# A limit of six gathers in flight on GpSimd's stream of expert rows

**Trace summary.** The page is one execution under the profiler, slowest core; times in us unless marked ns, Lnnn a source line. Parts: engine busy times, 40 slices in busy tenths (PEclk is TensorE's granted clock), DMA queues, the critical chain, the costliest instruction groups (busy, mean ns, idle before and its releaser), DMA issues.

```text
span 1810.9 us, 16579 instructions
## 1 busy us (share of the span) xinstructions
PE 1110.1 (61%) x5557; PEld 544.0 (30%) x5557; DVE 1030.4 (57%) x2682; ACT 272.6 (15%) x656; POOL 1084.8 (60%) x1180
## 2 busy tenths in 40 slices
PE   9977999897778889953333377433333334433355
PEld 8974444365654755620000011100000000000001
DVE  5577756457565684765667865565665444444420
ACT  3422343221210332210000000000000001000000
POOL 5334356555456545666756766666666666666663
PEclk9988999899778879986665578766555566556557
DMA  7887899999998999999989999999999999999997
GB/s 241 327 308 258 324 338 377 365 341 344 402 345 310 366 345 391 411 389 376 382 333 358 390 364 383 366 372 371 366 370 370 367 370 372 380 368 370 370 369 274
DMA packets 178652, 643.92 MB, mean 356 GB/s; under 512 B 21728, under 2 KB 21736, under 8 KB 178440
## 3 DMA queue, kind: packets, MB, share of 16 engines
q0 software_dynamic: 156672, 570.49, 81.7%
q1 hardware_dynamic: 21320, 70.28, 10.8%
q10 hardware_dynamic: 576, 2.10, 0.3%
HBM read 637.24 MB, written 5.16 MB: 355 GB/s over the span
## 4 chain that ended last, share of the span: by engine, by line
PE 32%; DVE 21%; POOL 17%; another core or an unknown queue 14%; issue 12%; DMA 1%; ACT 1%; SPq 0%; DVEq 0%; POOLq 0%; ACTq 0%
PE pp L763 14%; POOL ring L721 8%; DVE ring L1239 6%; PE y L1056 5%; PE pp L773 4%; POOL w_ring L721 2%; POOL act_T L721 2%; DVE w_ring L1239 2%; POOL C_sample L721 2%; PE pp L842 2%; DVE act_T L1239 2%; DVE C_sample L1239 1%; POOL keys_T L721 1%; PE pp L1013 1%
## 5 line engine op out<-in xcount | busy, mean ns | idle before, releaser
L721 POOL DMA_INDIRECT ring<-in_u_experts,expert_idx x316 | 304.5, 964 | 281.1 <-issue 79.0
L721 POOL DMA_INDIRECT ring<-in_v_experts,expert_idx_by_token x342 | 329.3, 963 | 219.9 <-remote 90.5
L1239 DVE SCALAR_TENSOR_TENSOR ring<-ring,x_normed 128x1024 f32<-128x1024 f32 x316 | 372.9, 1215 | 134.3 <-DMA ring<-in_u_experts,expert_idx 105.5
L1056 PE MATMUL a<-ring,z_columns 128*32 128x512 f32 x660 | 213.3, 956 | 178.9 <-DMA ring<-in_v_experts,expert_idx_by_token 106.6
L763 PE MATMUL pp<-act_T,w_ring 128*128 128x128 f32 (+2 forms) x1216 | 281.7, 393 | 12.7 <-ACT act_T L1920 4.8
L1056 PE MATMUL y<-ring,z_columns 128*32 128x512 f32 x792 | 229.8, 772 | 77.5 <-DMA ring<-in_v_experts,expert_idx_by_token 49.3
L763 PEld LDWEIGHTS pp<-act_T,w_ring 128*128 128x128 f32 x1216 | 191.4, 203 | 103.4 <-issue 94.4
L1056 PE MATMUL a<-w_ring,z_columns 128*32 128x512 f32 x124 | 77.3, 967 | 78.1 <-DMA ring<-in_v_experts,expert_idx_by_token 48.6
L773 PE MATMUL pp<-w_ring,act_T 128*128 128x128 f32 (+1 forms) x832 | 111.1, 294 | 22.0 <-issue 10.7
L1056 PEld LDWEIGHTS a<-ring,z_columns 128*32 128x32 f32 x660 | 36.8, 146 | 271.6 <-issue 270.8
L773 PEld LDWEIGHTS pp<-w_ring,act_T 128*128 128x128 f32 (+1 forms) x832 | 103.6, 189 | 35.5 <-issue 33.4
(11 more groups left out here) (355 smaller groups left out, 1802.5 us busy)
## 6 DMA issues: line engine op xcount, KB each, us to landing
w_ring<-in_w_all SPq DMA_DIRECT2D x100, 512.0 KB
ring<-in_w_all SPq DMA_DIRECT2D x12, 512.0 KB, 9.6
ring<-in_v_experts,expert_idx_by_token POOLq DMA_INDIRECT x342
ring<-in_u_experts,expert_idx POOLq DMA_INDIRECT x316
x_res<-in_x_prompt SPq DMA_DIRECT2D x4, 512.0 KB, 15.7
C_sample<-in_state_C SPq DMA_DIRECT2D x4, 512.0 KB
out_C_s<-C_sample ACTq DMA_DIRECT2D x4, 512.0 KB
out_y_p<-x_res SPq DMA_DIRECT2D x16, 128.0 KB
```

The lines of the kernel that those rows point to most:

```text
L721: pool.indirect_dma_start(out=slot[s], out_offset=None, in_=a["u_experts"] if kind == "u" else a["v_experts"], in_offset=bass.IndirectOffs ...
L1056: ins = pe.matmul(total[low:low + 32, half * 512:(half + 1) * 512], zcols[:, part % 2, lo:lo + 32], rhs, start=False, stop=True, skip_grou ...
L1239: dve.scalar_tensor_tensor(out=slot[s], in0=slot[s], scalar=1.0, in1=xn_now[:, :], op0=ALU.mult, op1=ALU.mult, accum_out=dots[:, part % 4, ...
```

**Timings so far.**

- time, median of 3 runs: 1606.96 us (1605.22 to 1607.81)
- span of the profiled execution: 1810.9 us
- busy in the profile: TensorE, VectorE, GpSimd, ScalarE: 61%, 57%, 60%, 15%
- DMA queue of the gathers: 156,672 packets, 570.49 MB, 81.7% of 16 engines' span
- HBM traffic: 637.24 MB read, 5.16 MB written, 355 GB/s

**Computes.**

```python
def peer_ffn(xn, w_query, keys1, keys2, u_tab, v_tab):        # PEER_HEADS = 8, PEER_TOPK = 16
    ...
        q = (xt @ w_query).reshape(blk, PEER_HEADS, PEER_KEY_DIM).astype(jnp.float32)
        ...
        experts = e1 * N_KEYS + e2                            # 128 experts of 16,384 for each token
        gate = jax.nn.softmax(top_sc, axis=-1)
        u_sel = u_tab[experts]                                # rows of 1024 float32
        act = jax.nn.gelu(jnp.einsum('nd,nhkd->nhk', xt, u_sel).astype(jnp.float32), approximate=False)
        z = (gate * act).astype(xt.dtype)
        return jnp.einsum('nhk,nhkd->nd', z, v_tab[experts])
```

**Patch.** From the seventh gather after the entry `WIDER_AT` on (entry 414 of the plan), GpSimd waits, behind its wait for the slot, until the gather six entries earlier in the plan has landed whole. At most six gathers are then in flight. The order of the gathers, the slots and all other engines' programs stay.

```diff
 LATE_PICKS = [FIRST[2]]
 PLAN = plan_gathers()
+AT_WIDER = PLAN.index(("u", WIDER_AT))
+IN_FLIGHT = 6
...
             parts, parts_v = 0, 0
-            for kind, n in PLAN:
+            for k, (kind, n) in enumerate(PLAN):
                 s, times, before = PLACE[kind, n]
                 t = tile_of(n)
...
                     pool.wait_ge(u_free, before[1] + 1)
                 elif before:
                     pool.wait_ge(v_done, before[1] // 4 * 4 + 4)
+                if k >= AT_WIDER + IN_FLIGHT:
+                    s_then, times_then, _ = PLACE[PLAN[k - IN_FLIGHT]]
+                    pool.wait_ge(land[s_then], 16 * (times_then + 1))
                 at = n % (8 * PART)
                 rows = idx
```

**Outcome.** New time over old: 1.0113, so slower.

| | time, median | range |
|---|---|---|
| before | 1607.38 us (4 runs) | 1605.22 to 1610.36 |
| after | 1627.34 us (4 runs) | 1623.37 to 1627.86 |

The ratio is 1.0113, with a 95% interval from 1.0095 to 1.0131: by the ratio the limit of six makes the kernel about 18 us slower (the two medians lie 20 us apart). The time lies in the range that was forecast. It is on the slower side of the forecast, which gave 1609 us and the highest chance to no difference.

A forecast was written before the change was run, and what follows sets the result against it. GpSimd's issue and the transfers together were taken to set the pace; nothing removed, holds given back by shorter pauses, a few microseconds for extra waits, so close to zero: 1609 us, 8 in 10 between 1588 and 1640 us.

The forecast's parts named there:

- The waits themselves cost a few microseconds at most: One wait added to 674 gathers: a few microseconds for the extra waits and for moments with DMA engines unequally far.
- A hold is zero to 0.3 us, since a gather lands 6.6 to 7.7 us after its start and six starts take 7.44 us: At GpSimd's added wait: an issue moves only if the sixth predecessor, begun 7.44 us earlier, is under way; at most 0.3 us.
- Five gathers stay queued, so the engines should not run dry: When a hold ends, some 7 us of transfers remain queued, and a new gather needs under 1 us of GpSimd.
- What GpSimd loses in a hold, the next pause gives back: GpSimd's 18 unnamed pauses, 93.8 us, should shrink since fewer transfers are then outstanding, bringing the sum close to zero.
- the 1.40 us that the forecast had worked out: Mean time per gather from the changed gather on: 512 KB / 374 GB/s, being 1.24 us of issue plus the pauses.
- Engines kept in step might move more bytes: Late gather stream: DMA engines in step could make the kernel faster, no size given, no sign in the rows; faster 0.25.
- The rival that was named, holds on a fourth of the gathers at 50 us: Pauses do not shrink and 0.3 us holds hit a fourth of 674 gathers: some 50 us, about 1657 us; slower 0.37.
- VectorE and TensorE are under half busy: From the changed gather on, both engines under half busy, while the DMA engines are 0.95 to 0.96 busy.

**Why the prediction was partly right and partly wrong.**

The main cause of the slowdown: a stall of GpSimd's sequencer of about 2.2 us, at every 88th gather, which was hidden as long as the sequencer ran ahead of its engine, and which the limit of six exposes. Waiting for a landing only six gathers back keeps the sequencer within about 1 us of the engine, where it had some 15 us with the same waits for the 24th gather back. (The sequencer is the part of GpSimd whose semaphore instructions the trace shows; the engine executes the gathers behind it.) Each of the seven stalls then stops the issue for 2.05 to 2.48 us, against an ordinary 0.30 us, and the queue of transfers is too short to cover it: around one of them the transfers fell from 418 to 316 GB/s for 4 us and 353 GB/s for 8 us, which is (102 x 4 + 65 x 8) / 418 = 2.2 us of transfer time. At all seven together the packets fell short of 419 GB/s by 16.5 us of transfer time, most of the 18 us; with the same waits for the 24th gather back they lost nothing there. With the limit lifted at only these places the packets lost 0.5 us there and the kernel took 1610.09 us, 1.0009 of before (0.9995 to 1.0023); with as many gathers lifted elsewhere they lost 16.5 us and it took 1626.82 us, 1.0117 (1.0100 to 1.0134).

- **"The waits themselves cost a few microseconds at most": right.** With the same waits for the 24th predecessor the kernel took 1609.25 us, a ratio of 1.0000 (0.9985 to 1.0014).
- **"A hold is zero to 0.3 us, since a gather lands 6.6 to 7.7 us after its start and six starts take 7.44 us": about right on the ordinary holds, on an incomplete sum.** A gather landed 6.57 us after its start in the mean (440 of the 674 have all their signals in the trace), and a held one started 0.74 us behind the landing signal, a term that was left out: the hold begins at a landing time of 6.7 us and not 7.4 us. Single holds reached 1 us. Even so the ordinary holds, which the kernel with the limit lifted at the seven places keeps, cost 0.09%, which can't be told from zero.
- **"Five gathers stay queued, so the engines should not run dry": this step failed.** It counted the transfers that are left when a hold ends, and took it that GpSimd then goes on at once. At the seven places it went on more than 2 us later, with 1.2 to 1.8 gathers' worth of packets still to come, where other gathers began with about three. What the step overlooked is that a wait for a recent event takes away the sequencer's lead. No row of the profile before told of that lead: while it lasts, the engine shows no wait.
- **"What GpSimd loses in a hold, the next pause gives back": this failed too.** The pauses that were to give it back, of some 6 us each, in which GpSimd waited for something that the profile can't name, 93.8 us of them, were in one profiled execution only. In a second profile of the same kernel, of 1609.6 us, there are none, and the gathers start 1.25 us apart in the mean and not the 1.40 us that the forecast had worked out. The forecast had noted that the profiled span of 1810.9 us was longer than the timed runs, and still built this step on it.
- **"Engines kept in step might move more bytes": no.** The 16 signals of one landing came within 1.8 us of each other with the limit of six and within 4.3 us with 24 (medians), and where GpSimd was not stopped both moved 416 to 420 GB/s.
- **The time.** Forecast 1609 us, 1588 to 1640 us, with nearly equal chances for no difference and slower. Measured 1627.34 us, in the range, and slower by 1.13%; that it lies in the range is luck as far as the mechanism goes, since the sum held no term for the stall. The rival that was named, holds on a fourth of the gathers at 50 us, had the right direction, but neither its size nor its places.
- **"VectorE and TensorE are under half busy": a misreading that changed nothing.** In the stages from 1200 to 1400 and from 1400 to 1600 us of the profile before, VectorE is busy for 117.26 and 92.33 of 200 us, 59% and 46%, and TensorE for 37% and 40%. The sum of the forecast does not use it.

Why eight in flight cost nothing although most of the pauses remain: the sequencer then has a lead of 2.7 us in the median, which covers a part of the stall, and a queue that is two gathers longer goes on moving while GpSimd stands. At the seven places the packets lost 2.3 us, and the time stayed at 1608.67 us, 0.9997 (0.9986 to 1.0008). With seven in flight they lost 7.4 us and the time was 1615.41 us, with six 16.5 us and 1627.34 us; with four, where nearly every gather is held, it was 1862.89 us.

What the stall is stays open. It sits at the same gathers, 88 apart, in every kernel with the added waits, with 4, 6, 7, 8 and 24 in flight, though the gathers started 1.25 us apart in one of them and 1.65 us in another: it is counted and not timed. The Trainium skill's page "Runtime: NRT & Kernel Launch", section "Instruction fetch mechanics", states that a sequencer fetches its program in blocks of 256 instructions, and that crossing into the next block is mostly hidden. The trace speaks against this fetch as the stall. With 24 in flight the added wait instructions begin 12 gathers later than with six, at entry 432 and not 420, and the stalls have not moved: what is counted are gathers and not instructions. And of the packets that the trace puts down to instructions, 8,192 or 16,384 bytes each, a series comes about every 128 gathers in the kernel before and about every 64 with the added waits, not every 88; with six in flight none begins within 8 us of the stall before entry 596 or of the one before entry 772. Whether the kernel before has the stall too, its trace does not show, as there is no wait instruction in it by which to see the sequencer. The Trainium skill's page "Advanced Engine Details and Errata", section "Sequencer Loop", says that a sequencer pushes the engine instructions that it reads into a queue, where they wait for their semaphores; the trace agrees, with a lead of 15.2 us in the kernel with 24 in flight.

**What to carry to other kernels.**

Before a wait is added to an engine that issues transfers, ask how far its sequencer runs ahead, and not only whether the event will have come: a wait for something recent takes most of that lead away, and a stall that it hid can then stop the issue. If transfers are to be limited, the limit has to cover the landing, the reaction to its signal and the longest stop of the issue, which here took eight: seven still cost 0.4%, six 1.1%. And a profile whose span is 13% above the timed runs is to be taken again before a row of it carries a sum.

**What the runs showed of the hardware that was not expected.**

- With 24 in flight GpSimd's sequencer passed its waits 15.2 us in the median, some 12 gathers, before the engine came to the gather; a held gather started about 0.74 us after the last landing signal.
- Every 88 gathers the sequencer stood: 2.70 us between two of its waits while it had a lead, and about 2.2 us of stopped issue where it had almost none.
- Without a limit the sixteen signals of one landing drifted apart, to a median of 4.2 us and up to 7 us, and the median landing of the largest group of gathers took 10.7 us. That cost nothing: the transfers ran at 419 GB/s.
